# Opening of a two-layer token mixer: second projection block ahead of two modulation blocks, small loads behind the eighth block

### Which function is being tuned?

```python
def ada_modulation(cond, w, b):          # six vectors of 1024 per layer and per kind of token
    mod = jax.nn.silu(cond) @ w + b
    mod = mod.reshape(mod.shape[:-1] + (6, D_MODEL))
    return [mod[..., j, :][..., None, :] for j in range(6)]

def modulate(x, shift, scale):
    return x * (1 + scale) + shift

def even_project(h, w_in):               # h (tokens, 1024), w_in (1024, 3072)
    nq, nk, nv, dq, dk, dv = jnp.split(h @ w_in, splits, axis=-1)
    ...
    # lambda of the differential attention, needed only after the scores:
    lam = jnp.exp(jnp.sum(lp[0] * lp[1])) - jnp.exp(jnp.sum(lp[2] * lp[3])) + lam_init
```

### Which lines change?

The ring now starts with modulation, modulation, projection, projection, modulation, modulation. TensorE does the first halves (chunks 0 to 3) of four products in the opening, where it did two, and only the second halves of these four in the main loop. The constants are issued ahead of ring position 8 and the seven small loads once position 7 (the eighth block) has landed. The lambda step on VectorE and ScalarE is later. One idle matmul is gone.

```diff
-EIN_AT = (2,) + tuple(EIN0 + 2 * q for q in range(1, 6))
+EIN_AT = (2, 3) + tuple(EIN0 + 2 * q for q in range(2, 6))
-ADA_SLOTS = ([0, 1, 3, 4] + [EIN0 + 2 * q + 1 for q in range(6)] + [EIN0 + 12 + q for q in range(3)]
+ADA_SLOTS = ([0, 1, 4, 5, 6] + [EIN0 + 2 * q + 1 for q in range(1, 6)] + [EIN0 + 12 + q for q in range(3)]
...
             pe.wait_ge(S("x_mod"), 2)
             project(0, 0, 4)
+            project(1, 0, 4)
             ada_rows(pe, 2, bank[6])
-            project(1, 0, 4)
+            project(2, 0, 4)
             ada_rows(pe, 3, bank[7])
             for job in (2, 3):
                 ada_columns(pe, job, bank[4 + job])
-            spin(1)
+            project(3, 0, 4)
             pe.wait_ge(S("x_mod"), 4)
             pe.wait_ge(S("ident_or_y"), 16)
...
-                project(n, 4 if n < 2 else 0, KC)
+                project(n, 4 if n < 4 else 0, KC)
...
             log_exp_table(act)
-            act.wait_ge(S("lam_dots"), 1)
-            act.activation(lam_w[:, 0:2], lam_w[:, 0:2], ACT.Exp).then_inc(S("lam_exp"), 1)
             for n in range(12):
...
+            act.wait_ge(S("lam_dots"), 1)
+            act.activation(lam_w[:, 0:2], lam_w[:, 0:2], ACT.Exp).then_inc(S("lam_exp"), 1)
             ada_copy(act, ADA_PROJ - 1, bank[6])
...
-            dve.wait_ge(S("even_in"), 112)
-            lamp = ...        # lambda step, now inside the loop at q == 3
...
             for k in range(RING):
                 sp.dma_start(ring[:, k, :], slots[k]).then_inc(slot_full[k], 16)
-                if k == ADA_FIRST:
-                    sp.dma_start(cst[:, P:N_CONST], consts[:, P:N_CONST]).then_inc(S("consts_in"), 16)
             for pos in range(RING, N_SLOTS):
                 k = pos % RING
+                if pos == EIN_AT[2]:
+                    sp.dma_start(cst[:, P:N_CONST], consts[:, P:N_CONST]).then_inc(S("consts_in"), 16)
...
             pool.dma_start(act_t[:, :, :], x_t).then_inc(S("x_in"), 16)
-            pool.wait_ge(slot_full[0], 16)
+            pool.wait_ge(slot_full[1], 32)
             for dst, src in ((nkc, nat_kc), (nvc, nat_vc), (dkc, diff_kc), (dvc, diff_vc), (bias, nat_bias), (lam_p, lam_in), (even_c, even_consts)):
```

More of the change, by code:

```diff
@@ L1806, in _ @@
                     .then_inc(S("x_mod"), 1)
-            dve.wait_ge(S("even_in"), 112)
-            lamp = lam_p.rearrange("p (a b n) -> p a b n", a=2, b=2)
-            ch.link(dve.tensor_tensor(rope_1[:, 0:128].rearrange("p (a n) -> p a n", a=2), lamp[:, :, 0], lamp[:, :, 1], ALU.mult))
-            dve.tensor_reduce(lam_w[:, 0:2], rope_1[:, 0:128].rearrange("p (a n) -> p a n", a=2), AX, ALU.add).then_inc(S("lam_dots"), 1)
             for q in range(6):
@@ L1816, in _ @@
                     continue
+                if q == 3:
+                    dve.wait_ge(S("even_in"), 112)
+                    lamp = lam_p.rearrange("p (a b n) -> p a b n", a=2, b=2)
+                    ch.link(dve.tensor_tensor(rope_1[:, 0:128].rearrange("p (a n) -> p a n", a=2), lamp[:, :, 0], lamp[:, :, 1], ALU.mult))
+                    dve.tensor_reduce(lam_w[:, 0:2], rope_1[:, 0:128].rearrange("p (a n) -> p a n", a=2), AX, ALU.add).then_inc(S("lam_dots"), 1)
+                    dve.wait_ge(S("lam_dots"), 1)
                 n = 2 * q + 1
```

### Where does the old version spend its time?

One profiled execution on the slowest core, in us unless ns is written; L12 is line 12 of the kernel. 1 busy time (PEld: TensorE's weight loads), 2 busy tenths in 40 slices (PEclk: granted clock), 3 DMA queues, 4 the chain that ended last, 5 costly groups with the idle time before them and its releaser, 6 DMA issues. The chain is left out here.

```text
span 1107.2 us, 13949 instructions
## 1 busy us (share of the span) xinstructions
PE 992.3 (90%) x5538; PEld 568.3 (51%) x5538; DVE 348.4 (31%) x820; ACT 216.9 (20%) x513; POOL 134.4 (12%) x149
## 2 busy tenths in 40 slices
PE   7899998898899898979999998899698989898986
PEld 3344456764333333337787677588586323333334
DVE  1101125248101010123333767678427400101004
ACT  2110045132101000103333521213103200000003
POOL 1000000000000000001000266575001000000000
PEclk9899999899989999989999999999798999999998
DMA  9995782064999999994655400222234699999991
GB/s 377 406 408 220 315 310 77 29 244 188 401 427 428 429 427 426 428 427 172 236 220 191 190 1 1 76 76 77 77 113 191 262 411 426 426 428 429 428 382 38
DMA packets 22443, 299.48 MB, mean 270 GB/s; under 512 B 2592, under 2 KB 2720, under 8 KB 4320
## 3 DMA queue, kind: packets, MB, share of 16 engines
q1 hardware_dynamic: 20880, 292.45, 64.4%
q0 software_dynamic: 1488, 6.03, 1.4%
HBM read 295.32 MB, written 3.15 MB: 270 GB/s over the span
## 5 line engine op out<-in xcount | busy, mean ns | idle before, releaser
L558 PE MATMUL bank<-ring,arena 128*32 128x512 f32 (+1 forms) x1216 | 200.1, 598 | 7.5 <-DMA ring<-slots 7.5
L576 PE MATMUL bank<-ring,arena 128*32 128x512 f32 (+1 forms) x608 | 114.4, 685 | 34.1 <-DMA ring<-slots 29.0
L558 PEld LDWEIGHTS bank<-ring,arena 128*32 128x32 f32 (+1 forms) x1216 | 60.9, 123 | 142.6 <-issue 132.6
L832 DVE TENSOR_TENSOR arena<-arena,bank 128x256 f32<-128x256 f32 x28 | 11.8, 421 | 300.9 <-ACT arena L661 300.9
L986 PE MATMUL bank<-act_t,ring 128*128 128x256 f32 x384 | 89.5, 387 | 2.0 <-DVE act_t L442 2.0
L1540 PE MATMUL bank<-ring,act_t 128*128 128x512 f32 x192 | 87.2, 607 | 3.2 <-DVE act_t L1805 2.4
L576 PEld LDWEIGHTS bank<-ring,arena 128*32 128x32 f32 (+1 forms) x608 | 32.3, 135 | 97.1 <-issue 87.2
L986 PEld LDWEIGHTS bank<-act_t,ring 128*128 128x128 f32 x384 | 72.3, 193 | 16.3 <-issue 4.2
L899 POOL COPY arena<-arena 128x512 f32 (+1 forms) x34 | 17.5, 515 | 384.9 <-PE bank L558 306.1
L916 PE MATMUL bank<-act_t,ring 128*128 128x256 f32 x256 | 61.2, 402 | 1.6 <-ACT act_t L1278 0.9
L1540 PEld LDWEIGHTS bank<-ring,act_t 128*128 128x128 f32 x192 | 36.0, 193 | 51.2 <-issue 46.4
(11 more groups left out here) (325 smaller groups left out, 1290.1 us busy)
## 6 DMA issues: line engine op xcount, KB each, us to landing
ring<-slots SPq DMA_DIRECT2D x138, 2048.0 KB, 12.6
cst<-consts SPq DMA_DIRECT2D x1, 1260.5 KB, 36.5
act_t<-x_t POOLq DMA_DIRECT2D x1, 1024.0 KB, 12.7
ring<-state POOLq DMA_DIRECT2D x1, 1024.0 KB, 5.1
out_st<-arena POOLq DMA_DIRECT2D x4, 256.0 KB, 4.1
out_y<-arena SPq DMA_DIRECT2D x4, 256.0 KB, 2.1
par<-params SPq DMA_DIRECT2D x1, 613.0 KB, 3.9
arena<-nat_bias POOLq DMA_DIRECT2D x1, 512.0 KB, 22.1
```

The lines of the kernel that those rows point to most:

```text
L558: last = pe.matmul(bk[to:to + wide, :], x[:, 4 * m + c, wide * e:wide * e + wide], w[:, c, 512 * t:512 * t + 512], start=(m == 0 and c == ...
L576: last = pe.matmul(bank[3][to:to + wide, :], ht[:, col + wide * e:col + wide * e + wide], w[:, f, 512 * t:512 * t + 512], start=(f == 0), ...
```

### How long did it take before?

| | |
|---|---|
| median of 3 runs | 1106.36 us (1096.42 to 1106.67) |
| span of the profiled execution | 1107.2 us |
| PE busy | 992.3 us, 90% |
| DVE, ACT, POOL busy | 31%, 20%, 12% |
| ring loads | 138 of 2 MB, 12.6 us median from issue to landing |
| constants load | 1260.5 KB, 36.5 us from issue to landing |
| HBM read | 295.32 MB |

### What did the forecast say?

The prediction took DMA, full at 422 GB/s, as the opening's bound. Taking 8.6 us out of the main loop, less a 2.0 us later start, gave a 6.6 us gain: 1099.8 us, range 1091 to 1105.

### Did it help?

Faster: a run takes 0.61% less time than it did.

| | before | after |
|---|---|---|
| median (20 runs each) | 1107.47 us (1096.42 to 1115.22) | 1098.32 us (1090.85 to 1107.46) |
| ratio | | 0.9939, 95% interval 0.9918 to 0.9959 |
| span of the profiled execution | 1107.2 us | 1102.7 us |
| PE busy in it | 992.3 us | 992.3 us |

The ratio means a gain of 0.61% of about 1107 us, 6.8 us. Single runs of either kernel spread over 17 to 19 us, so two profiled spans say little by themselves (they differ by 4.5 us).

What follows compares the result with a forecast made beforehand.

Steps and rivals of the forecast that it cites:

- The bound of the opening: Opening: DMA full at 422 GB/s; PE waits 2.33 us for the third modulation block, 2.43 us for modulated chunks, low clock after.
- The sum: Main loop's first four products: 22.8 us become 14.2, removing 8.6 us; less 2.0 us of later start, gain 6.6 us.
- a later start of the loop: End of the opening: half 3 runs to about 47.8 us, so the main loop starts 2 us later than 45.74.
- What is taken out of the main loop there is worth its full length: From 45.74 us to the projection's end PE works without a gap, so work removed there counts in full.
- The clock: Start of the main loop: 1.4 of the 8.6 us removed is low clock, since PE now works up to the loop.
- The late loads: Small loads and constants (3 MB) end near 56 us; the ninth block, needed at 66, should land by 63.
- The rival: Ninth block, queued behind constants and small loads, lands some 6 us late, dropping the clock again: no faster, 1107 us.
- Does the gain last: Later stages follow PE or begin streaming when PE frees slots, so the 6.6 us gain lasts to the end.

### Why was the prediction nearly right in time and wrong in its weights?

The main cause of the measured outcome is that the seven small loads, and with them the constants, left the stream of the opening. With only these loads moved, and the lambda step that needs them, the first transpose after the projection started at 134.4 us instead of 141.2, 6.7 of the change's 7.4 us, and the kernel took 0.9930 of its time before (0.9899 to 0.9961); the full change took 0.9939 (0.9918 to 0.9959), 1098.32 us median. With the new order and the early halves kept and all these loads back in their places, 0.7 us of the 7.4 was left and the ratio was 1.0005, though the lambda step stayed late there. How the 6.7 us divide hangs on the order of the blocks: in the old order the small loads alone gave 6.35 us (ratio 0.9946, 0.9914 to 0.9978) and the constants 0.4; in the new order the small loads are worth 4.1 us and the constants 2.6. About 0.5 us of these parts is the earlier beginning of two of the executions.

The forecast was 1099.8 us, a gain of 6.6 us. That is close to the 6.8 us of the ratio, but the interval of the ratio reaches from 4.5 to 9.1 us, so the closeness of the total proves none of its terms; they are judged one by one.

- **The bound of the opening.** The prediction read DMA as the bound and PE as waiting 2.33 us for the third modulation block and 2.43 us for the modulated input, each wait followed by matmuls at the low clock. That held, but for 1.24 us of the second wait, which came from GpSimd and not from DMA (below). The forecast landings near 34 and 39 us for the third and fourth block held too (taken up at 34.04 and 39.52 us). The small loads were issued by GpSimd from 14.4 us on, beside blocks that already kept the 16 DMA engines at full share, and took 7.9 to 24.4 us to land; issued from 49 us on, they took 3.3 to 6.1 us. The Trainium skill (DMA: Bandwidth & Descriptors, Issuing engines are not separate DMA queues) says that DMAs issued from several engines run on the same 16 DMA engines and interleave; the trace agrees: with the small loads and the constants away the third modulation block was taken up at 28.97 us instead of 31.41, in the old order.
- **The sum.** It took 8.6 us out of the first four products (22.8 us at first, four late halves of 3.56 us after) and charged 2.0 us for a later start of the loop: 6.6 us. In the trace the loop lost 8.4 us up to the fifth product and started 1.0 us later, so the fifth product came 7.4 us earlier. The later start was the term mis-sized: the loop began near 46.7 us and not at 47.8. The sum's own steps add up to 47.0 us if the third block's matmuls run at full clock and to 48.6 if they run at the low one; 47.8 is the middle of the two, and the trace took the first way (1.92 us after a wait of 1.95 us).
- **The step that failed: what the gain was put down to.** "What is taken out of the main loop there is worth its full length" is true, but the prediction weighed the whole change only and named the small loads in half a sentence, as the reason why blocks land at 24, 29, 34 and 39 us. The pieces tell another story. With the loads in their old places the later start of the loop is not 1.0 but 7.7 us, and only 0.7 us is left. The new order puts the third and fourth modulation blocks one slot of 5 us further back, and without the early halves the transpose fell 8.4 us behind that of the old order with the same late loads (142.8 against 134.4 us). The halves return 9.1 us. Order and halves together are worth 0.7 us with the loads late and 0.7 us with them early: two large terms that cancel.
- **The clock.** The prediction counted 1.4 us for the low clock at the start of the loop. In the old order with late loads the waits ahead of the third modulation block and of the loop shrank to 0.18 and 1.20 us, full clock followed both, and that gave 1.64 and 1.41 us, 3 of 6.7 us. Idle matmuls in the two waits, with no load moved, got 2.5 us of the 7.4, about 0.7 of it an earlier landing in that execution.
- **A term that was not seen.** VectorE's multiplication on the modulated input took 2.17 us in the kernel before and 0.69 us after. GpSimd's addition on the bias ran from 42.07 to 44.42 us, and VectorE's operation, begun at 42.80, ended 0.55 us after it. The bias and the window arrive with the small loads, so moving these moved the collision away; it was worth 1.24 us from the columns to the loop in the old order. The Trainium skill (SBUF — State Buffer, SBUF: two separate sides) describes a port pair shared by VectorE and GpSimd as an exclusive lock, held for a whole instruction, when VectorE reads two SBUF inputs and GpSimd reads SBUF; the trace agrees, as the later of the two operations ended only behind the earlier one.
- **The late loads.** Feared was a ninth block behind constants and small loads that lands late and stops PE near 66 us. The small loads had landed by 58.3 us (56 was said), PE took up the ninth block at 65.33 us without a wait, and DMA was down to a third of its share from 60 to 65 us. The rival did not come to pass.
- **Does the gain last.** It was forecast to reach the end unchanged. 7.4 us at the transpose and 6.8 us by the ratio agree within the interval (4.5 to 9.1 us). The two profiled spans differ by 4.5 us only, as the one after drew a clock of 0.83 instead of 0.91 between 135 and 200 us.

What stays open: whether the full change is any better than moving the loads alone. 0.7 us at the transpose, from one execution each, is less than the interval of the totals (0.9939 and 0.9930, each with 0.2 to 0.3% either way). Open too is how much of the 8.4 us that the new order costs without the early halves would stay with idle matmuls in the waits, since 2.8 us of it are low clock.

### What carries over to other kernels?

In an opening bound by DMA, list every load in flight before the first dependent work and move those not needed yet behind those that are, first of all the ones that another engine issues in parallel; here 1.8 MB of them were worth about 6 us in the old order of the blocks and about 4 in the new. Judge a bundle of changes by its pieces: a reordering that costs 8 us and an overlap that returns 9 look like one good idea when only their sum is measured. Where single runs spread by more than the effect, compare the start of the same instruction in each trace, behind the stretch that was changed, and look at an instruction ahead of that stretch too: here the executions differed by up to 0.55 us before the change could act.

### What did the runs show of the hardware?

- The granted clock of TensorE, which has the levels 1.2 and 2.4 GHz: waits of 2.33, 2.43, 2.53, 2.97 and 5.02 us in the opening were each followed by matmuls at the low level (16 that take 1.92 us took 3.30 to 3.60; 8.54 instead of 7.13 at the loop; in the kernel before the mean granted clock was 0.66 of full from 30 to 35 and from 45 to 50 us), waits of 0.18 to 1.95 us mostly were not. But one of 1.20 us was, for longer (9.97 instead of 7.13 us), where waits of 1.62 and 2.97 us and a row at the low level (3.32 us for 16 matmuls) had gone before it; the same 1.20 us in the kernel with only the loads moved cost nothing.
- An operation of VectorE that takes 0.69 us took 2.17 and 2.72 us when it began while GpSimd's bias addition ran, and ended 0.55 us after it both times. In the second case GpSimd had begun 0.1 us after a VectorE operation did and took 2.79 us itself instead of 2.35. It went both ways.
